# A hybrid decoder layer on eight cores: the order of loads and engine work in the opening

**Trace summary.** How to read it: one execution, slowest core, us unless ns; L and a number is a source line. 1 busy time by engine, 2 the same in 40 slices (tenths; PEclk the granted TensorE clock), 3 DMA queues, 4 the chain that set the end, 5 groups by cost and what they waited for, 6 DMA issues and landing times.

```text
span 288.8 us, 4473 instructions; the slowest of 8 cores (283.5 to 288.8 us)
## 1 busy us (share of the span) xinstructions
PE 250.0 (87%) x1388; PEld 118.3 (41%) x1388; DVE 159.5 (55%) x256; ACT 104.0 (36%) x185; POOL 110.6 (38%) x153
## 2 busy tenths in 40 slices
PE   0237669998989999999998999999989999999890
PEld 0223325544544444444443444444434444444330
DVE  0342360368665763488755743787557414555573
ACT  3171203443542356434332366054323432222131
POOL 0274985088651229860001289800012693000121
PEclk9999959999999999999999999999999999999997
DMA  6989999999600559000000790000003400000033
GB/s 162 253 177 148 162 179 205 204 206 208 127 0 3 188 191 311 9 0 2 1 2 0 260 314 10 0 1 0 3 0 124 169 4 0 2 0 1 0 138 158
DMA packets 10648, 28.33 MB, mean 98 GB/s; under 512 B 3712, under 2 KB 4736, under 8 KB 9728
## 3 DMA queue, kind: packets, MB, share of 16 engines
q1 hardware_dynamic: 8512, 19.51, 21.1%
q0 software_dynamic: 2112, 8.52, 18.1%
HBM read 27.30 MB, written 9.24 MB: 127 GB/s over the span
## 4 chain that ended last, share of the span: by engine, by line
PE 65%; POOL 10%; DMA 10%; DVE 5%; issue 5%; ACT 2%; SPq 1%; DVEq 0%; POOLq 0%; ACTq 0%
PE pP L336 43%; PE pO L378 19%; DMA w_in_bf<-w_in 6%; DMA xt<-xp 4%; POOL s2buf L774 4%; POOL s4buf L774 2%; DVE hsb L646 1%; PE pT L315 1%; POOL s8buf L774 1%; ACT junk L438 1%; POOL rx L732 1%; POOL s16buf L774 1%; POOL rx L729 1%; DVE A L625 1%; PE pW L346 1%
## 5 line engine op out<-in xcount | busy, mean ns | idle before, releaser
L336 PE MATMUL pP<-hT,w_in_bf 128*128 128x512 bf16 x768 | 176.5, 384 | 7.1 <-DMA w_in_bf<-w_in 5.1
L336 PEld LDWEIGHTS pP<-hT,w_in_bf 128*128 128x128 bf16 x768 | 74.1, 99 | 93.7 <-issue 11.6
L378 PE MATMUL pO<-w_out_bf,mix 128*128 128x512 bf16 x256 | 57.0, 379 | 3.4 <-DVE hsb L646 3.0
L729 POOL TENSOR_SCALAR rh<-ssh 128x1 f32<-128x1 f32 (+1 forms) x17 | 3.2, 190 | 130.3 <-ACT junk L438 130.3
L378 PEld LDWEIGHTS pO<-w_out_bf,mix 128*128 128x128 bf16 x256 | 24.3, 98 | 34.1 <-issue 6.5
L438 ACT ACTIVATE junk<-hsb 128x1024 bf16<-128x1024 f32 (+1 forms) x17 | 18.0, 1057 | 49.2 <-DVE hsb L646 49.2
L646 DVE TENSOR_TENSOR hsb<-pO,xt 128x512 f32<-128x512 f32 x32 | 21.7, 689 | 20.2 <-PE pO L378 20.0
L490 ACT ACTIVATE sa<-pP 128x512 f32<-128x512 f32 x16 | 9.6, 597 | 46.9 <-PE pP L336 46.9
L620 DVE TENSOR_TENSOR sa<-pP,sa 128x512 f32<-128x512 f32 x16 | 11.0, 690 | 27.7 <-PE pP L336 27.7
L655 DVE SCALAR_TENSOR_TENSOR hsb<-hsb,rh,fgb 128x1024 f32<-128x1024 f32 (+1 forms) x17 | 22.4, 1315 | 5.3 <-POOL rh L732 5.3
L566 DVE SCALAR_TENSOR_TENSOR xsb<-xt,rx,gb 128x1024 bf16<-128x1024 f32 x12 | 16.7, 1392 | 13.8 <-POOL rx L732 13.8
(11 more groups left out here) (71 smaller groups left out, 206.8 us busy)
## 6 DMA issues: line engine op xcount, KB each, us to landing
xt<-xp SPq DMA_DIRECT2D x16, 512.0 KB, 6.1
yp<-hsb SPq DMA_DIRECT2D x16, 512.0 KB, 2.9
w_in_bf<-w_in POOLq DMA_DIRECT2D x5, 1024.0 KB, 22.3
w_out_bf<-w_out POOLq DMA_DIRECT2D x2, 1024.0 KB, 36.9
w_in_bf<-w_in POOLq DMA_DIRECT2D x4, 256.0 KB, 6.9
gb<-ng SPq DMA_DIRECT2D x1, 512.0 KB, 6.8
fgb<-fg SPq DMA_DIRECT2D x1, 512.0 KB, 12.4
v_ext_s<-sp SPq DMA_DIRECT2D x1, 480.0 KB, 12.5
```

The lines of the kernel that those rows point to most:

```text
L336: ins = t.matmul(bank[:, 0:n], lhsT=w_in[:, off + kc * width:off + kc * width + 128], rhs=hT_of(b)[:, kc, 0:n], start=(kc == 0), stop=(kc ...
L378: ins = t.matmul(pO[h][0:m, :], lhsT=mix_of(b)[:, kc, c0:c0 + m], rhs=w_out[:, h, kc, :], start=(i == 0), stop=(i == 7))
L729: t.tensor_scalar(out=dst[0:m, gs:gs + 1], in0=src[0:m, gs:gs + 1], scalar1=1.0 / D, scalar2=EPS, op0=ALU.mult, op1=ALU.add).then_inc(p_ow ...
```

**Old kernel.**

| what | us |
|---|---|
| median of 3 runs | 291.17 (290.05 to 291.31) |
| profiled execution, own time | 290.36 |
| its span on the slowest core (core 1) | 288.8 |
| spans of the eight cores | 283.5 to 288.8 |
| TensorE matmul busy | 250.0 (87%) |
| VectorE, GpSimd, ScalarE busy | 159.5, 110.6, 104.0 |

**Task.**

```python
def layer(x, conv_buf, pool_buf):                 # D = 1024, once for prompt, once for samples
    h = x * rsqrt(mean(x*x) + EPS) * norm_g
    b, c, u, z_a, v, z_b = split(h @ w_in)         # w_in 1024 x 3072, six parts of 512
    up = concat(conv_buf, c * u)
    y_a = b * conv3(up, conv_w) * silu(z_a)
    vp = concat(pool_buf, v)                       # four groups, trailing windows 2, 4, 8, 16
    pooled = window_mean(vp) - v
    y_b = (pooled @ pool_w) * pool_scale * silu(z_b)
    x = x + concat(y_a, y_b) @ w_out               # 1024 x 1024
    return x * rsqrt(mean(x*x) + EPS) * final_g    # and the last rows of up and vp
```

**Modification.** The two gains come as one row of 2 x 1024 numbers in two 4 KB loads at the head of ScalarE's queue, into one partition of `xt[4]` and `xt[5]`. Four matmuls with a row of ones spread them over 128 partitions in the PSUM banks `pP`; VectorE copies two into `gb`, ScalarE two into `fgb`. SyncE's queue carries x0 to x3 and the samples first; constants and states wait for the first zb piece. Each of the first four tiles is normalised, transposed and evacuated in two halves, by ScalarE and VectorE, and ScalarE's squares are mixed with its evacuations. Weight pieces follow the roots, zb comes in two pieces, and the last three pieces precede the window sums. The v chunks of block 0 all precede those of the samples. x4 and x5 wait for piece 7 (u, c, za, b of j = 1), x6 and x7 for piece 8.

```diff
-W_PIECES = [[(COL_V + 128 * g, 128)] for g in GS_DOWN] + [[(COL_ZB, 512)]] + [
+W_PIECES = [[(COL_V + 128 * g, 128)] for g in GS_DOWN] + [[(COL_ZB + 256, 256)], [(COL_ZB, 256)]] + [
...
# TensorE
+            def spread_gains(i):
+                pe.wait_ge(m_g, 32)
+                pe.wait_ge(p_id.sem, p_id.n("ones"))
+                t.matmul(pP[i][:, :], lhsT=ones[:, :], rhs=xt[4 + i // 2][0:1, (i % 2) * 512:(i % 2 + 1) * 512], start=True,
+                         stop=True).then_inc(pe_g.up(i), 1)
+            def first_transposes(gs):
...
+                for h in range(2):
+                    pe.wait_ge(d_xs.sem, d_xs.n((gs, h)))
+                    for kc in range(4 * h, 4 * h + 4):
+                        ins = t.transpose(out=first_bank(gs, h)[:, kc - 4 * h, :], in_=xsb[gs % 2][:, kc * 128:(kc + 1) * 128],
+                                          identity=ident_bf[:, :])
+                    ins.then_inc(pe_tr.up((gs, h)), 1)
...
-            for gs in range(4):
-                transposes(gs, gs % 2, alt=(gs % 2 == 1))
+            spread_gains(0)
+            spread_gains(1)
+            first_transposes(0)
+            spread_gains(2)
+            first_transposes(1)
+            spread_gains(3)
+            first_transposes(2)
+            first_transposes(3)
             for g in GS_DOWN:
                 project(0, "v", g)
-                if g == 3:
+                if g == 1:
                     transposes(16, 0)
+            for g in GS_DOWN:
                 project(S, "v", g)
...
# ScalarE
-            for gs in SUBS[:5]:
-                square("x", gs)
-            evacuate(0)
-            evacuate(2)
+            square("x", 0)
+            square("x", 1)
+            first_evacuate(0)
+            square("x", 2)
+            first_evacuate(1)
+            square("x", 3)
+            first_evacuate(2)
+            first_evacuate(3)
+            square("x", 16)
+            take_fgb(2)
+            take_fgb(3)
...
# GpSimd
             rstd("x", 0)
+            w_piece(0)
             rstd("x", 1)
-            pool.wait_ge(*x_landed(2))
-            w_piece(0)
+            w_piece(1)
             rstd("x", 2)
+            w_piece(2)
             rstd("x", 3)
-            for k in range(1, 4):
-                w_piece(k)
+            w_piece(3)
+            w_piece(4)
+            w_piece(5)
+            w_piece(6)
             t.dma_start(out=pw[:], in_=pw_d).then_inc(m_pw, 16)
             rstd("x", 16)
-            w_piece(4)
-            w_piece(5)
+            w_piece(7)
+            w_piece(8)
+            w_piece(9)
             for g in GS_DOWN:
                 window_sums(0, g)
-                if g > 0:
-                    w_piece(9 - g)
...
# SyncE
-            load_x(0)
-            t.dma_start(out=gb[:], in_=ng_d).then_inc(m_g, 16)
-            for gs in (1, 2, 3, 16):
+            for gs in (0, 1, 2, 3, 16):
                 load_x(gs)
+            sp.wait_ge(m_w[4], 16)
             t.dma_start(out=cw[:], in_=cw_d).then_inc(m_const, 16)
...
-            t.dma_start(out=fgb[:], in_=fg_d).then_inc(m_const, 16)
-            sp.wait_ge(m_w[4], 16)
+            sp.wait_ge(pe_g.sem, pe_g.n(3))
+            sp.wait_ge(m_w[7], 16)
             load_x(4)
             load_x(5)
-            sp.wait_ge(m_w[5], 16)
+            sp.wait_ge(m_w[8], 16)
             load_x(6)
             load_x(7)
```

More of the change, by code:

```diff
@@ L104, in build_program @@
     sp_d = din("sp", [128, 4, 15 * NS]).ap()
-    ng_d = din("ng", [128, D]).ap()
+    gains_d = din("gains", [1, 2 * D]).ap()
     win_d = din("w_in", [128, W_TOT]).ap()
@@ L110, in build_program @@
     wout_d = din("w_out", [128, NKC * D]).ap()
-    fg_d = din("fg", [128, D]).ap()
     yp = dout("yp", [SEQ, D]).ap()
@@ L138, in build_program @@
         neghalf = sb("neghalf", [128, 1])
+        ones = sb("ones_row", [1, 128])
         tmpfix = sb("tmpfix", [128, 16])
@@ L172, in build_program, with first_bank @@
         pT3 = pT[:].rearrange("p (k t) -> p k t", k=NKC)
-        pO0b3 = pO[0].bitcast(BF16)[:].rearrange("p (k t) -> p k t", k=NKC)
+        first_banks = [[pT[:, 0:512], pO[0].bitcast(BF16)[:, 0:512]],
+                       [pW.bitcast(BF16)[:, 0:512], pO[1].bitcast(BF16)[:, 0:512]]]
+        def first_bank(gs, h):
+            return first_banks[gs % 2][h].rearrange("p (k t) -> p k t", k=4)
         def rows(gs):
@@ L221, in build_program @@
         for b in range(4):
-            CHUNKS += [(x, "v", g) for g in GS_DOWN for x in GROUP[b]]
+            CHUNKS += [(x, "v", g) for x in GROUP[b] for g in GS_DOWN]
             CHUNKS += [(x, "zb", g) for g in GS_DOWN for x in GROUP[b]]
@@ L228, in build_program @@
         OUTS = [0, 1, 16, 2, 3] + list(range(4, 16))
+        HALVES = [(gs, h) for gs in range(4) for h in range(2)] + [16] + list(range(4, 16))
         BG = [(x, g) for b in range(4) for x in GROUP[b] for g in GS_DOWN]
@@ L236, in build_program @@
         SQ += [("x", gs) for gs in range(12, 16)] + [("h", gs) for gs in range(8, 16)]
-        pe_tr = Count(sem("pe_tr"), SUBS)
+        pe_g = Count(sem("pe_g"), range(4))
+        pe_tr = Count(sem("pe_tr"), HALVES)
         pe_ch = Count(sem("pe_ch"), CHUNKS)
@@ L244, in build_program @@
         a_sq = Count(sem("a_sq"), SQ)
-        a_ev = Count(sem("a_ev"), [gs for gs in SUBS if gs not in (1, 3)])
+        a_g = Count(sem("a_g"), [2, 3])
+        a_ev = Count(sem("a_ev"), SUBS)
         a_ch = Count(sem("a_ch"), [c for c in CHUNKS if c[1] in ("v", "zb", "u", "za")])
@@ L249, in build_program @@
         d_init = Count(sem("d_init"), ["halo"])
-        d_xs = Count(sem("d_xs"), [0, 1, 2, 3, 16] + list(range(8, 16)))
-        d_ev = Count(sem("d_ev"), [1, 3])
+        d_g = Count(sem("d_g"), [0, 1])
+        d_xs = Count(sem("d_xs"), [k for k in HALVES if k not in range(4, 8)])
+        d_ev = Count(sem("d_ev"), range(4))
         d_ch = Count(sem("d_ch"), [c for c in CHUNKS if c[1] in ("c", "b")])
@@ L260, in build_program @@
         d_own = Steps(sem("d_own"))
-        p_id = Count(sem("p_id"), ["neghalf", "bf"])
+        p_id = Count(sem("p_id"), ["neghalf", "ones", "bf"])
         p_rx = Count(sem("p_rx"), SUBS)
@@ L300, in _, with transposes @@
             pe = Engine(t)
-            def transposes(gs, q, alt=False):
+            def spread_gains(i):
[4 more added lines that the diff above has]
+            def first_transposes(gs):
+                pe.wait_ge(p_id.sem, p_id.n("bf"))
+                if gs >= 2:
+                    pe.wait_ge(a_ev.sem, a_ev.n(gs - 2))
+                    pe.wait_ge(d_ev.sem, d_ev.n(gs - 2))
+                for h in range(2):
[4 more added lines that the diff above has]
+                    ins.then_inc(pe_tr.up((gs, h)), 1)
+            def transposes(gs, q):
                 m = rows(gs)
-                bank = pO0b3 if alt else pT3
                 if gs in (4, 5, 6, 7):
@@ L308, in transposes @@
                     pe.wait_ge(d_xs.sem, d_xs.n(gs))
[L309 to L313, removed]
+                if gs == 16:
+                    pe.wait_ge(d_ev.sem, d_ev.n(2))
+                pe.wait_ge(a_ev.sem, a_ev.n(gs) - 1)
                 for kc in range(NKC):
-                    ins = t.transpose(out=bank[:, kc, 0:m], in_=xsb[q][0:m, kc * 128:(kc + 1) * 128],
+                    ins = t.transpose(out=pT3[:, kc, 0:m], in_=xsb[q][0:m, kc * 128:(kc + 1) * 128],
                                       identity=ident_bf[0:m, 0:m])
@@ L326, in project @@
                     pe.wait_ge(evac(was).sem, evac(was).n(was))
+                elif place < 2:
+                    pe.wait_ge(d_g.sem, d_g.n(place))
+                else:
+                    pe.wait_ge(a_g.sem, a_g.n(place))
                 piece, off, width = W_TABLE[COLS[kind] + 128 * i]
@@ L330, in project @@
                     for gs in ([16] if b == S else range(4 * b, 4 * b + 4)):
-                        if gs in (1, 3):
+                        pe.wait_ge(a_ev.sem, a_ev.n(gs))
+                        if gs < 4:
                             pe.wait_ge(d_ev.sem, d_ev.n(gs))
-                        else:
-                            pe.wait_ge(a_ev.sem, a_ev.n(gs))
                 for kc in range(NKC):
@@ L439, in square, with take_fgb, first_evacuate @@
                              accum_out=dst[0:m, gs:gs + 1]).then_inc(a_sq.up((kind, gs)), 1)
+            def take_fgb(i):
+                act.wait_ge(pe_g.sem, pe_g.n(i))
+                t.activation(out=fgb[:, (i - 2) * 512:(i - 1) * 512], in_=pP[i][:, :],
+                             func=AF.Copy).then_inc(a_g.up(i), 1)
+            def first_evacuate(gs):
+                act.wait_ge(pe_tr.sem, pe_tr.n((gs, 0)))
+                t.activation(out=hT[0][:, 0:4, gs * 128:(gs + 1) * 128], in_=first_bank(gs, 0),
+                             func=AF.Copy).then_inc(a_ev.up(gs), 1)
             def evacuate(gs):
@@ L493, in first_tap @@
                 act.wait_ge(d_ch.sem, d_ch.n((b, "c", j)))
-                act.wait_ge(m_const, 48)
```

(49 more changed lines are left out.)

**Effect.** Change in run time: +6.7%.

| | before | after |
|---|---|---|
| median, us | 290.61 (289.10 to 291.31, 4 runs) | 309.82 (309.43 to 310.65, 4 runs) |
| ratio to before, 95% interval | | 1.0672 (1.0621 to 1.0724) |
| span of the core shown, us | 288.8 (core 1) | 308.1 (core 7) |
| TensorE matmul busy, us (page) | 250.0 | 257.9 |

The kernel became 19.2 us slower. First the page: the head, TensorE's and the clock's row of 40 slices, and the group of the projections (busy, mean, and idle before it with its releaser).

The account below looks back on a forecast made before the run. TensorE was taken to bound the kernel, 250.0 of 288.8 us busy, with nearly all its large gaps in the opening. Sum: 291.2 - 9.3 (two opening gaps) + 1.5 (x5 wait) = 283.4 us, range 280.5 to 288.0.

Parts of the forecast that it names:

- with 1 MB less to move I expect x5 near 49 us, a loss of 1 to 2 us: ScalarE's wait for x5, whose square precedes take_u of the next round: x5 near 49 us, giving back 1 to 2 us.
- The prediction's own way to the other side: x5 still lands near 59.5 us behind the weight stream, ScalarE stands before take_u, the gain becomes wait: about 291 us.
- Second gap: TensorE's 5.05 us stand after v: zb pieces, issued near 17 us, should land before v ends, minus 5 us.
- First gap: Opening before v starts at 22.29 us: earlier weights and gains put the fourth tile in hT at about 18 us, minus 4 us.
- Both lie in series on the path: The savings before v starts and before zb starts both count in full on the path: minus 9 us.

**Why the prediction was wrong.**

It forecast 283.4 us, with a chance of 85% for faster; the kernel took 309.82 us against 290.61 us.

**The main cause.** The four loads of constants and states, moved behind the first zb piece, ran beside the weight stream on GpSimd's queue, and x4 and x5, the tiles of x that ScalarE squares before it takes u for the round j = 1, stood behind them in SyncE's queue. The DMA engines served the weights' queue and SyncE's queue packet by packet: from 51 to 68 us 399 packets of the one and 398 of the other, 2.89 MB and 0.05 MB. The convolution state of 64 KB, in 512 packets of 128 bytes, landed 43.7 us after its issue, at 73.8 us; issued at the start of the kernel it had taken 11.9 us. ScalarE stood for it for 25.82 us, and TensorE behind ScalarE for 25.10 us. With only these loads moved in the kernel before, it took 315.24 us against 290.63 us; with them put back but the late gates of x4 and x5 (piece 7 in place of zb) kept, the changed kernel took 300.73 us; with only the gates put back 310.37 us; with both put back 288.66 us, 0.8% faster than before (ratio 0.9922, 0.9891 to 0.9952). So both moves cost, and the loads hide the gates. The Trainium skill, "DMA: Bandwidth & Descriptors", section "Queues, rings and completion order", says that each DMA engine goes round between the queues that have work, a packet at a time; the trace agrees, 399 to 398.

**The step that failed: "with 1 MB less to move I expect x5 near 49 us, a loss of 1 to 2 us".** The prediction set some 9 us, won in the opening, against this one loss. x5 could be squared only at 76.94 us, and the state, which stands ahead of it in ScalarE's order and in the queue, was not in the sum at all: the states' leaving the opening was counted as a gain for the weights and their later landing at nothing. The estimate went by bytes, and these fell by 1 MB; the wait goes by turns beside a stream of packets of 7 KB on average. With the same 64 KB in 128 packets in place of 512 the state landed at about 58 us in place of 73.8 us. And even with the loads and the gates put back x5 was squared at 57.52 us, not near 49 us.

**The prediction's own way to the other side had the wait in the right place and too small a size.** By it x5 lands as late as before, near 59.5 us, because the weight stream holds the DMA engines, ScalarE stands before it takes u, and the gain turns into that wait: 291 us. It did not ask what the change puts ahead of x5 in its queue, nor did it count that x4 and x5 would be issued later, at 49.25 us in place of 38.43 us.

**The step "Second gap", minus 5 us, held.** The zb pieces were to land before v ends. zb started with no wait for weights, at 32.71 us in place of 38.49 us.

**The step "First gap", minus 4 us, did not.** The fourth tile was to be in `hT` at about 18 us, and v to start then. v started at 21.89 us, 0.4 us earlier than before. TensorE got the gains only at 5.91 us, and one spread of 512 fp32 columns took two passes of about 1.06 us, so the gain was whole at 10.45 us, not 9 us; and VectorE started on the third and fourth tile 2.96 and 2.97 us after the one before. With the last two spreads taken out from between the transposes the tiles followed every 2.59 us, and each still waited for VectorE: normalise, transpose and evacuate one tile, then the next.

**"Both lie in series on the path" failed too.** This step took every microsecond won in the two gaps for one off the time, but for the loss to x5. With the loads and the gates put back the round j = 0 began 8.4 us earlier than before (u taken at 41.93 us against 50.34 us), but ScalarE took u for the next round only 2.0 us earlier, as x5 landed only 2.0 us earlier (ScalarE stood for it in both, 3.07 us and 2.50 us), and the kernel was 2.0 us faster. TensorE stood 4.0 us for `pool_w` on the way. With the last two spreads moved behind the transposes v began 4.4 us later again; TensorE's wait for `pool_w` shrank to 0.45 us, x5 came 1.2 us sooner still, and the kernel took 286.93 us, no longer than that. The opening's gain was bounded by transfers behind it.

One event orders all the kernels: ScalarE's take of u for j = 1 (its first evacuation of the round out of PSUM), which follows the square of x5. Times are against the kernel before as timed beside each; the kernels at +10.1, +15.8, +19.7 and +24.6 us have one time each.

| kernel | take of u for j = 1, us | against before | time against before, us |
|---|---|---|---|
| before | 60.62 | | |
| change without late loads and gates, last two spreads behind the transposes | 57.36 | -3.3 | -4.2 |
| change without late loads and late gates | 58.58 | -2.0 | -2.0 |
| change without late loads | 69.48 | +8.9 | +10.1 |
| change, state in 128 packets | 75.24 | +14.6 | +15.8 |
| the change | 78.00 | +17.4 | +19.2 |
| change without late gates | 78.18 | +17.6 | +19.7 |
| before, with late loads | 81.10 | +20.5 | +24.6 |

What is left between the columns of the change, 1.8 us, can be put down to the clock after the hole: TensorE's timeline shows the first chunk of the prompt behind the hole at 3.57 us and the next at 2.85 us, against 1.89 us at the full clock, together 2.6 us more, which is more than is left; the granted clock was 0.50 of full speed from 60 to 80 us, its lower level, while TensorE was busy for 1.28 of 20 us, and 0.89 on average from 80 to 100 us.

```profile
78.72 3.57 PE L363 MATMUL pP<-hT,w_in_bf 128*128 128x512 bf16 x8 [25.10 <-ACT cu_ext_s L519]
...
82.53 2.85 PE L363 MATMUL pP<-hT,w_in_bf 128*128 128x512 bf16 x8
...
85.89 1.89 PE L363 MATMUL pP<-hT,w_in_bf 128*128 128x512 bf16 x8
```

**What to carry to other kernels.**

Before a small load is moved later, count its packets and ask what other queue will be streaming then: beside the weight stream here it got one packet a turn, with 126 bytes a packet as with 1.5 KB on average, and all that stood behind it in its queue waited too. When a stage is to come earlier, list every transfer that the next stages wait for, in the order of the engine that waits; the gain is bounded by the one that lands last, as here x5, which came 2.0 us earlier behind an opening that was 8.4 us earlier. Two waits that end within a few microseconds of each other are told apart only by undoing each alone and both together.

**What the runs showed of the hardware that was not expected.**

- Two queues with work for the same DMA engines got equal numbers of packets: 399 and 398 in 17 us with 7 KB and 126 bytes a packet, 126 and 130 in another kernel with 7 KB and 1.5 KB on average. The queue with small packets moved 0.05 MB in that time.
- 64 KB in 128-byte runs took 11.9 us from issue to landing at the start of the kernel before, with few weight packets beside it (64 against 1986 of SyncE's queue from 7 to 18.5 us), and 43.7 us beside the full weight stream; in 512-byte runs, behind the same pooling state, 27.6 us. With the loads early in the changed kernel the same 64 KB again took 11.9 us, although from 14 to 18.1 us 325 weight packets went beside 594 of SyncE's queue; these weight packets held 1.8 KB on average (0.59 MB), not 7 KB. That the size of the other queue's packets sets the price of a turn fits this, but no run changed it alone.
- A load of 2 KB, moved behind the zb piece in the kernel before, took 19.0 us to land; at the start of the same kernel it took 12.3 us.
- A matmul of one row by 512 fp32 columns was recorded as two passes of 1.06 us; two such spreads took 3.75 us.
